# A hybrid attention and mixture-of-experts layer: another order of DVE in the attention ticks, the scatter put into the output, and block pairs for the three heaviest experts

## The chip, the cores and the metric

The kernel runs on one core of a Trainium2 chip. Its metric is the device time of one execution in microseconds (us); before the change the median of three runs is 1616.15 us (1615.32 to 1617.51). All arithmetic is in fp32. The program has 53886 instructions, written engine by engine in raw form: every engine has its own list of instructions in an order fixed by hand, and waits on named semaphores.

## The reference, cut to what matters

One transformer layer over 512 tokens of width 1024:

```python
mod = silu(c) @ w_ada + b_ada                      # six vectors: shift, scale, gate, twice
h = rms_norm(x, norm1_g) * (1 + sc1) + sh1
proj = h @ w_in                                    # columns for two attention groups
# group A: differential attention, 4 heads: a = softmax(q1 k1) - lam * softmax(q2 k2); a @ v; rms_norm per head
# group B: sparse attention, 8 heads: index scores = sum_h relu(iq_h . ik) * iw_h,
#          the 128 best keys of each query (top-k), softmax over them, @ latent, @ w_uv
x = x + g1 * (concat(A, B) @ w_out)
h2 = rms_norm(x, norm2_g) * (1 + sc2) + sh2
logits = h2 @ router_w + router_b                  # 32 experts, 4 per token, gates = softmax(top 4)
for each expert e, over its tokens:
    g = min(h2 @ w_gate[e] + b_gate[e], 7);  u = clip(h2 @ w_up[e] + b_up[e], -7, 7)
    y = (g * sigmoid(1.702 g) * (u + 1)) @ w_down[e] + b_down[e]
x = x + g2 * sum over a token's experts of gate * y
```

## The kernel before, in words

**Steps and ticks.** The projection runs in 24 steps (6 groups of columns times 4 tiles of 128 tokens). Steps 0 to 10 run by themselves; in steps 8, 9 and 10 TensorE puts one index-score product (`index_unit`, L806) between two projection matmuls (L795), ScalarE takes its ReLU (L614), and DVE adds it into the score tile `AM[i]` (`index_scores`, L1185 and L1187). Then come 55 *ticks* (`for n in range(NSTEP)`, the same loop on TensorE, ScalarE and DVE). Ticks 0 to 31 each hold one sparse head (key product L902, DVE masked max L1270, ScalarE exp L637, transposes L889, product with the latent, output L961, DVE scaling L1305). Ticks 32 to 47 each hold one differential head (two key products L914; DVE max L1278 to L1280; ScalarE exp L648; DVE combination "a", L1288 to L1291; transposes L889; value product L948; DVE scaling L1299). Ticks 0 to 38 also hold a third of a projection step each. From tick 38 on, `JOBS` adds the output projection (L859) of token tile i in ticks 38+4i to 41+4i, with its normalisation and transposes.

**Stages inside a tick.** TensorE works in tick n on unit n (key product), n-1 (transposes) and n-2 (value product). DVE before the change follows, in tick n: max of unit n, combination "a" of differential unit n-1, scaling of n-2 (n-3 for sparse heads), the head work of a projection step, two rounds of top-k, then the jobs.

**Top-k.** A round (`topk_round`) is a max of 8 (L1194) and a replacement (L1195) over `AM[i]`; 16 rounds for each of the token tiles 1, 2 and 3, 48 in all, in that order. Tile i must be done before tick 8i. Ten of them stand in steps 9 and 10, the other 38 in ticks 0 to 18, two each.

**The gate matrix.** Between step 10 and tick 0, DVE makes eight diagonal tiles (`DIAG`, L1257), TensorE turns them into a broadcast (L823), and ScalarE copies it (L624).

**Routing** makes tables: the tokens of each block of 32 slots, the number of blocks of each expert, and the order in which the experts run: positions 0 and 1 are fixed, then lighter and heavier experts alternate, the three heaviest at positions 3, 5 and 7.

**The expert loop** runs over 78 blocks of 32 token slots. TensorE does in a block the gate product (L1071, 32 matmuls of 256 columns), the up product in two halves (L1053, 2 x 32 matmuls of 128 columns), the transposes of gate (L1079) and up (L1063), the transposes of the next block's rows (`rows_in`, L1027) and the down product (L1093). ScalarE copies and takes the sigmoid (L710 to L716), DVE does bias, clip and product (L1509 to L1527), the scale and shift of the next rows, and the weighted result `yv` (L1544). GpSimd gathers the next rows (L451), copies `yv` into `ysb` (L489) and scatters that, with addition, into `acc_scratch` in HBM (L492). SP loads the 12 MB of each expert's weights into two sets of buffers, four pieces for each of gate, up and down; a piece is loaded when the last block of the expert two positions back has done with it (`gate_done`, `up_done1`, `down_done`). After the last scatter SP copies `acc_scratch` into `out` (L391).

## Time and profile before

| | before |
|---|---|
| median of 3 runs | 1616.15 us |
| the profiled execution, its own time | 1616.54 us |
| its span (first to last instruction) | 1614.7 us |
| TensorE matmul busy, share of the span | 1426.7 us, 88% |
| DVE busy | 591.7 us, 37% |
| ScalarE busy | 251.9 us, 16% |
| GpSimd busy | 324.4 us, 20% |
| HBM read, mean over the span | 462.11 MB, 297 GB/s |

1.8 us of the execution lie outside the span. The 40 slices of the page are 40.4 us each: the digits say how busy an engine is in tenths, `PEclk` is the clock granted to TensorE. Slices 0 to 11 are attention, 12 is routing, and from 13 on the expert loop runs, with the DMA engines near full from slice 13, but for four slices (15, 17, 19, 21) at 270 to 281 GB/s:

```profile
PE   5986879976777897999999999999999999988885
DVE  1146796444447221233333332223333323222221
PEclk8998999998896897999999999999999999998997
GB/s 367 308 215 105 53 53 1 1 53 17 14 161 239 375 416 415 270 412 277 412 281 412 280 410 407 402 412 402 402 410 410 411 412 412 411 412 416 411 414 133
```

### The profile page before, as it was taken

What the parts mean: (1) busy time and instruction counts of PE and PEld (TensorE: products, weight loads), DVE (VectorE), ACT (ScalarE), POOL (GpSimd) and SP (SyncE); (2) the same over time, 40 slices, a digit from 0 to 9 for tenths busy, and PEclk for the clock granted to TensorE, in tenths of its full rate; (3) what the DMA queues carried; (4) which work ended last, traced back from release to release, by engine and by line L of the source; (5) the groups of instructions that cost most, each with busy time, mean ns of one, the idle gap of its engine ahead of it and who ended that gap; (6) DMA issues with size and microseconds to landing.
All of it is one profiled execution on the core that took longest, in us unless ns stands there. A gap on an engine that the chain in (4) does not pass through costs nothing.

```text
span 1614.7 us, 53886 instructions
## 1 busy us (share of the span) xinstructions
PE 1426.7 (88%) x22298; PEld 903.2 (56%) x22299; DVE 591.7 (37%) x1778; ACT 251.9 (16%) x730; POOL 324.4 (20%) x510
## 2 busy tenths in 40 slices
PE   5986879976777897999999999999999999988885
PEld 2553445644444554666666666666666666655552
DVE  1146796444447221233333332223333323222221
ACT  2132334522210000111111111111111111110100
POOL 1200000000002221222223222322222322321221
PEclk8998999998896897999999999999999999998997
DMA  9852110010045999797979799999999999999994
GB/s 367 308 215 105 53 53 1 1 53 17 14 161 239 375 416 415 270 412 277 412 281 412 280 410 407 402 412 402 402 410 410 411 412 412 411 412 416 411 414 133
DMA packets 88507, 477.14 MB, mean 296 GB/s; under 512 B 10612, under 2 KB 21848, under 8 KB 39256
## 3 DMA queue, kind: packets, MB, share of 16 engines
q1 hardware_dynamic: 72480, 454.49, 68.7%
q0 software_dynamic: 15568, 21.79, 6.2%
q10 hardware_dynamic: 424, 0.43, 0.1%
q8 instruction: 19, 0.31, 0.1%
q14 instruction: 16, 0.13, 0.0%
HBM read 462.11 MB, written 16.65 MB: 297 GB/s over the span
## 4 chain that ended last, share of the span: by engine, by line
PE 57%; DVE 17%; DMA 17%; issue 3%; ACT 3%; SPq 1%; DVEq 0%; POOL 0%; POOLq 0%; ACTq 0%
PE psum L1093 15%; PE psum L1071 14%; DMA W<-w_down 13%; PE psum L1053 7%; PE psum L795 7%; PE psum L859 3%; DMA W<-w_up 2%; PE psum L1079 2%; DVE SMALL L1514 2%; DVE SMALL L1509 2%; ACT SMALL L714 2%; DMA W<-w_in 2%; DVE W L1195 2%; DVE SMALL L1194 1%; DVE SMALL L1512 1%
## 5 line engine op out<-in xcount | busy, mean ns | idle before, releaser
L1053 PE MATMUL psum<-W,SMALL 128*32 128x128 f32 x9984 | 339.4, 280 | 10.7 <-DMA W<-w_up 10.7
L1093 PE MATMUL psum<-W,SMALL 128*32 128x256 f32 x4992 | 312.3, 390 | 24.1 <-DMA W<-w_down 17.9
L1071 PE MATMUL psum<-W,SMALL 128*32 128x256 f32 x4992 | 288.5, 383 | 26.9 <-issue 24.4
L1053 PEld LDWEIGHTS psum<-W,SMALL 128*32 128x32 f32 x9984 | 279.7, 109 | 47.6 <-DMA W<-w_up 14.4
L1071 PEld LDWEIGHTS psum<-W,SMALL 128*32 128x32 f32 x4992 | 161.7, 111 | 145.3 <-issue 43.9
L1093 PEld LDWEIGHTS psum<-W,SMALL 128*32 128x32 f32 x4992 | 147.0, 111 | 138.2 <-DMA W<-w_down 25.1
L1509 DVE TENSOR_TENSOR SMALL<-psum,biasT 128x256 f32<-128x256 f32 x78 | 33.1, 425 | 456.8 <-PE psum L1079 456.8
L795 PE MATMUL psum<-W 128*128 128x512 f32 (+1 forms) x384 | 168.8, 574 | 2.6 <-DMA W<-w_in 2.6
L492 POOL DMA_INDIRECT acc_scratch<-SMALL,gidx x78 | 124.5, 1596 | 73.3 <-POOL SMALL L489 65.3
L710 ACT ACTIVATE SMALL<-psum 128x256 f32<-128x256 f32 x78 | 30.0, 385 | 671.5 <-PE psum L1071 671.5
L477 POOL COPY SMALL<-SMALL 128x256 f32<-128x256 f32 x78 | 31.2, 401 | 444.4 <-PE psum L1027 438.8
L795 PEld LDWEIGHTS psum<-W 128*128 128x128 f32 x384 | 73.3, 196 | 64.5 <-issue 55.3
L451 POOL DMA_INDIRECT SMALL<-xhat_scratch,gidx x81 | 87.8, 1084 | 72.3 <-POOL gidx L478 46.3
L1544 DVE SCALAR_TENSOR_TENSOR SMALL<-psum,tab,SMALL 128x256 f32<-128x256 f32 x78 | 37.8, 484 | 146.3 <-PE psum L1093 146.3
L1523 DVE TENSOR_TENSOR SMALL<-psum,biasT 128x128 f32<-128x128 f32 x156 | 45.5, 292 | 103.1 <-PE psum L1063 91.7
L889 PE MATMUL psum<-ident,W 128*128 128x128 f32 x120 | 24.0, 303 | 51.4 <-DVE W L1291 35.5
L489 POOL COPY SMALL<-SMALL 128x256 f32<-128x256 f32 x78 | 31.1, 398 | 181.1 <-DVE SMALL L1544 180.9
L421 POOL DMA_DIRECT2D acc_scratch<-W x1 | 0.6, 570 | 321.3 <-DVE W L1346 321.3
L859 PE MATMUL psum<-W 128*128 128x512 f32 x128 | 61.8, 635 | 0.0
L889 PEld LDWEIGHTS psum<-ident,W 128*128 128x128 f32 x120 | 14.8, 150 | 75.5 <-DVE W L1291 45.4
L1063 PE MATMUL psum<-ident,SMALL 128*128 128x128 f32 x156 | 51.5, 330 | 2.4 <-DMA W<-w_down 2.4
L1063 PEld LDWEIGHTS psum<-ident,SMALL 128*128 128x128 f32 x156 | 21.7, 139 | 51.3 <-issue 51.3
(258 smaller groups left out, 1292.2 us busy)
## 6 DMA issues: line engine op xcount, KB each, us to landing
W<-w_up SPq DMA_DIRECT2D x128, 1024.0 KB, 28.7
W<-w_gate SPq DMA_DIRECT2D x128, 1024.0 KB, 25.2
W<-w_down SPq DMA_DIRECT2D x128, 1024.0 KB, 23.5
W<-w_ada SPq DMA_DIRECT2D x12, 2048.0 KB, 13.4
W<-w_in SPq DMA_DIRECT2D x5, 2048.0 KB, 7.6
W<-w_out SPq DMA_DIRECT2D x1, 4096.0 KB, 13.1
W<-x SPq DMA_DIRECT2D x4, 512.0 KB, 15.1
W<-x SPq DMA_DIRECT2D x1, 2048.0 KB, 7.8
```

The costliest lines, as they stand in the source:

```text
L451: pool.indirect_dma_start(out=xg, out_offset=None, in_=xhat_dram, in_offset=bass.IndirectOffsetOnAxis(ap=gidx[:, 0:1], axis=0), bounds_che ...
L492: pool.indirect_dma_start(out=acc_dram, out_offset=bass.IndirectOffsetOnAxis(ap=gidx[:, 1:2], axis=0), in_=ysb, in_offset=None, bounds_che ...
L795: ins = pe.matmul(bank[n % 2][:, 0:w], hT[:, k, t * P:(t + 1) * P], WIN[:, ch % 2, k, 0:w], start=(k == 0), stop=(k == KT - 1))
L859: ins = pe.matmul(bank[(4, 0)[hf]], mixT[:, i % 2, k, :], WOUT[:, k, hf * 512:(hf + 1) * 512], start=(k == 0), stop=(k == KT - 1))
L889: ins = pe.transpose(bank[6][:, kb * P:(kb + 1) * P], P1[:, buf, kb * P:(kb + 1) * P], ident)
L1053: ins = pe.matmul(bank[2 + hf][BS * q:BS * q + BS, 0:P], xT[:, k % 2, k // 2, :], w, start=(k == 0), stop=(k == KT - 1))
L1063: pe.transpose(bank[(5, 1)[hf]][:, 0:P], usb[:, hf * P:(hf + 1) * P], ident) \
L1071: ins = pe.matmul(bank[0][BS * q:BS * q + BS, 0:DQ], xT[:, k % 2, k // 2, :], GATE[s][:, k, DQ * q:DQ * q + DQ], start=(k == 0), stop=(k = ...
L1093: ins = pe.matmul(bank[6][BS * q:BS * q + BS, 0:DQ], aT[:, 4 * hf + i, :], DOWN[s][:, k, DQ * q:DQ * q + DQ], start=(k == 0), stop=(k == K ...
L1509: tt(gc, bank[4][:, 0:DQ].rearrange("p (j s) -> p j s", j=KT), bgT[:, :, bass.ds(e, 1)].to_broadcast(q), ALU.add).then_inc(sem("loop_step" ...
L1523: tt(uc[:, hs, :], up, buT[:, hs, bass.ds(e, 1)].to_broadcast(q), ALU.add).then_inc(sem("loop_step"), 1)
L1544: stt(yv, bank[6][:, 0:DQ], tab[:, bass.ds(b, 1)], G2H, ALU.mult, ALU.mult) \
```

## The change

1. **DVE in the ticks.** In a differential tick, DVE combines unit n itself, not unit n-1, so it waits for ScalarE's exponentials of the same tick; and the head work and the top-k rounds now stand ahead of this and of the scalings of n-2 and n-3.
2. **Top-k rounds** are spread otherwise: one after each of the 16 index scores of steps 9 and 10, none at the end of these steps; two in ticks 0, 1, 2 and in every third tick after, one in the others.
3. **DIAG** is made on GpSimd, in another buffer, as soon as its vector is there.
4. **Scatter into the output.** `acc_scratch` is `out` itself. GpSimd scatters straight from `yv`; DVE waits for the earlier scatter's landing before it writes `yv` (`leave`). Empty slots are left out by the bounds check, where they had rows of their own. The starting value of token tile 0 is stored by GpSimd, behind its first gather. The copy at the end goes.
5. **Single blocks (`one`)**: the gate transposes stand in the middle of the first half of up, and the transpose of the up half 0 also waits for `gclip`. `usb` shares `gsb`'s buffer.
6. **Block pairs (`two`)** at positions 3, 5 and 7: the last 4 of each expert's blocks (routing keeps at least 3 blocks for these) run two at a time, up in matmuls of 256 columns, both blocks' gate products before both up products before both down products. ScalarE now has loops by expert as the others.

```diff
-        acc_dram = nc.dram_tensor("acc_scratch", (Q * T + P, DQ), F32, kind="Internal").ap()
+        acc_dram = out.rearrange("t (h d) -> (t h) d", h=Q)
...
-            for q in range(4):
-                sp.dma_start(out[q * P:(q + 1) * P, :],
-                             acc_dram[Q * q * P:Q * (q + 1) * P, :].rearrange("(t h) d -> t (h d)", h=Q)) \
-                    .then_inc(sem("out_stored"), 16)
...
+            pool.wait_ge(sem("mod_read"), 3)
+            for k in range(KT):
+                ins = pool.tensor_tensor(DIAG[:, k, :], ident, mod[:, 16 + k:17 + k].to_broadcast([P, P]), ALU.mult)
...
+            pool.wait_ge(sem("start_ready"), 1)
+            pool.dma_start(acc_dram[0:Q * P, :].rearrange("(p h) d -> p (h d)", h=Q), x2[:, 0, :]) \
+                .then_inc(sem("scattered"), 16)
...
-                pool.tensor_copy(ysb, yv).then_inc(sem("ysb_ready"), 1)
-                pool.wait_ge(sem("ysb_ready"), b + 2)
-                settle(pool, "pool")
                 pool.indirect_dma_start(out=acc_dram, out_offset=bass.IndirectOffsetOnAxis(ap=gidx[:, 1:2], axis=0),
-                                        in_=ysb, in_offset=None, bounds_check=Q * T + P - 1, oob_is_err=True,
+                                        in_=yv, in_offset=None, bounds_check=Q * T - 1, oob_is_err=False,
...
+            def two(s, loads, bs):
+                xs = (xT, xTB)
+                for n in range(2):
+                    pe.wait_ge(sem("xTb_ready"), bs[n])
+                    for k in range(KT):
+                        loaded("gate", s, k, loads)
+                        if k == 4:
+                            next_rows(b1) if n == 0 else turn_gate(0)
...
+                for n in range(2):
+                    for k in range(KT):
+                        loaded("up", s, k, loads)
+                        if k == 4:
+                            turn_gate(1) if n == 0 else turn_up(0)
...
+                next_rows(b2)
+                down(s, aT, bank[6], loads, b1, lambda hf, i: turn_up(1) if hf == 0 and i == 1 else None)
+                pe.wait_ge(sem("aT_ready1"), b2)
+                down(s, aTB, bank[5], loads, b2, lambda hf, i: None)
...
                 own(ins, "rel_used", m + 1)
+                if i >= 2:
+                    topk_round(*rounds.pop(0))
...
-                if n >= 9:
-                    for _ in range(5):
-                        topk_round(*rounds.pop(0))
...
-                if d := unit(n - 1, "diff"):
+                if S0 < s_ and s_ - 1 < NTR:
+                    (head_sums, head_scale, head_turn)[p_](s_ - 1)
+                for _ in range(2 if n < 3 or p_ == 0 else 1):
+                    if rounds:
+                        topk_round(*rounds.pop(0))
+                if d := unit(n, "diff"):
...
+            def leave(b, b1, ps):
+                dve.wait_ge(sem("down_done"), b1 * WQ + WQ - 1)
+                dve.wait_ge(sem("scattered"), b1 * 16)
+                stt(yv, ps[:, 0:DQ], tab[:, bass.ds(b, 1)], G2H, ALU.mult, ALU.mult).then_inc(sem("yv_ready"), 1)
...
+            def two(x_e, b):
+                b1, b2 = dve.snap(b + 1), dve.snap(b + 2)
+                n = dve.snap(b * 7 + 2)
+                dve.wait_ge(sem("xg_used"), b2)
+                scale_shift(n, xTB)
+                gate_act(x_e, b1, n + 1)
+                gate_act(x_e, b2, n + 3, bank[5], gcB)
...
+                leave(b, b1, bank[6])
+                leave(dve.snap(b + 1), b2, bank[5])
```

On DVE, in tick 44 (the first differential head of token tile 3, 512 keys wide; the tile before is 384 wide), before, the rows from the max of the unit to the scaling are:

```order
L1278 MEMSET psum 64x2x64
L1279 TENSOR_REDUCE SMALL<-psum 128x2
L1280 TENSOR_SCALAR SMALL<-SMALL 128x2
L1288 TENSOR_SCALAR SMALL<-SMALL 128x1
L1289 RECIPROCAL SMALL<-SMALL 128x2
L1290 TENSOR_TENSOR SMALL<-SMALL 128x1
L1291 SCALAR_TENSOR_TENSOR W<-W,SMALL 128x384
L1299 TENSOR_SCALAR W<-psum,SMALL 128x128
```

and now, in the same tick:

```order
L1395 MEMSET psum 64x2x64
L1396 TENSOR_REDUCE SMALL<-psum 128x2
L1397 TENSOR_SCALAR SMALL<-SMALL 128x2
L1410 TENSOR_SCALAR SMALL<-SMALL 128x1
L1411 RECIPROCAL SMALL<-SMALL 128x2
L1412 TENSOR_TENSOR SMALL<-SMALL 128x1
L1413 SCALAR_TENSOR_TENSOR W<-W,SMALL 128x512
L1421 TENSOR_SCALAR W<-psum,SMALL 128x128
```

The rows look alike, but the combination was 384 wide, that of the unit before, and is now 512 wide, that of the unit whose max stands just above it.

On DVE, in tick 4 (a sparse head; the two rows of 128x512 are the scaling step of the projection's heads), before:

```order
L1270 ISA W,SMALL<-psum,W 128x128
L1270 ISA SMALL 128x1
L1272 TENSOR_SCALAR SMALL<-SMALL 128x1
L1303 RECIPROCAL SMALL<-SMALL 128x1
L1305 TENSOR_SCALAR W<-psum,SMALL 128x64
L1231 TENSOR_TENSOR W<-W,SMALL 128x512
L1233 TENSOR_TENSOR W<-W,SMALL 128x512
L1194 MAX SMALL<-W 128x8
L1195 MATCH_REPLACE W<-SMALL,W 128x384
L1194 MAX SMALL<-W 128x8
L1195 MATCH_REPLACE W<-SMALL,W 128x384
```

and now:

```order
L1387 ISA W,SMALL<-psum,W 128x128
L1387 ISA SMALL 128x1
L1389 TENSOR_SCALAR SMALL<-SMALL 128x1
L1354 TENSOR_TENSOR W<-W,SMALL 128x512
L1356 TENSOR_TENSOR W<-W,SMALL 128x512
L1301 MAX SMALL<-W 128x8
L1302 MATCH_REPLACE W<-SMALL,W 128x384
L1425 RECIPROCAL SMALL<-SMALL 128x1
L1427 TENSOR_SCALAR W<-psum,SMALL 128x64
```

One of two rounds has left the tick, and the scaling that waits for TensorE's last product of the tick has moved to its end.

On TensorE, in the expert loop, one block before is:

```order
L1071 MATMUL psum<-W,SMALL 32x256 x32
L1053 MATMUL psum<-W,SMALL 32x128 x32
L1079 MATMUL psum<-ident,SMALL 128x128 x2
L1053 MATMUL psum<-W,SMALL 32x128 x16
L1063 MATMUL psum<-ident,SMALL 128x128
L1053 MATMUL psum<-W,SMALL 32x128 x16
L1027 MATMUL psum<-ident,SMALL 128x128 x2
L1093 MATMUL psum<-W,SMALL 32x256 x4
L1063 MATMUL psum<-ident,SMALL 128x128
L1093 MATMUL psum<-W,SMALL 32x256 x28
```

and a pair of blocks now, from its fourth group of matmuls on (L1176 is gate, L1186 up, L1152 and L1161 the transposes of gate and up, L1070 `rows_in`, L1094 down):

```order
L1176 MATMUL psum<-W,SMALL 32x256 x32
L1152 MATMUL psum<-ident,SMALL 128x128 x2
L1176 MATMUL psum<-W,SMALL 32x256 x16
L1186 MATMUL psum<-W,SMALL 32x256 x16
L1152 MATMUL psum<-ident,SMALL 128x128 x2
L1186 MATMUL psum<-W,SMALL 32x256 x32
L1161 MATMUL psum<-ident,SMALL 128x128 x2
L1186 MATMUL psum<-W,SMALL 32x256 x16
L1165 REGISTER_ALU
L1070 MATMUL psum<-ident,SMALL 128x128 x2
L1094 MATMUL psum<-W,SMALL 32x256 x4
L1161 MATMUL psum<-ident,SMALL 128x128 x2
```

The up product is 64 matmuls of 256 columns for two blocks, where it was 128 of 128 columns; the gate and up buffers are read for the last time earlier, seen from the end of the expert.

## Rows read from the trace of the kernel before

**Rows 1.** Windows: bounds; us, busy PE, PEld, DVE, ACT, POOL; PEclk, DMA share, GB/s.
```profile
146.00:158.00 12.00, 0.41 (x2) 0.34 (x2) 10.10 (x33) 2.25 (x6) 0.00 (x0) 0.63 0.00 0
174.00:273.00 99.00, 83.10 (x351) 48.69 (x350) 85.28 (x254) 36.77 (x122) 0.00 (x0) 1.00 0.12 43
333.00:443.00 110.00, 75.06 (x242) 44.23 (x241) 48.33 (x137) 26.48 (x72) 0.57 (x1) 0.86 0.08 30
526.00:627.00 101.00, 84.61 (x1532) 51.81 (x1532) 24.53 (x74) 8.14 (x24) 22.92 (x38) 0.85 1.01 403
627.00:937.00 310.00, 302.02 (x6263) 201.24 (x6263) 94.75 (x283) 32.56 (x96) 89.37 (x140) 1.00 0.87 342
937.00:1583.00 646.00, 607.45 (x12344) 396.29 (x12347) 190.55 (x570) 63.77 (x188) 180.75 (x286) 0.98 1.02 409
```

**Rows 2.** Timeline between step 10 and tick 0; idle time before it in brackets.
```profile
155.95 1.66 DVE L1257 TENSOR_SCALAR W<-ident,mod 128x128 f32<-128x128 f32 x8
157.66 3.79 PE L823 MATMUL psum<-W,SMALL 128*128 128x128 f32 x16 [11.59 <-DVE W L1257]
161.49 1.08 ACT L624 ACTIVATE W<-psum 128x512 f32<-128x512 f32 x2 [12.39 <-PE psum L823]
162.78 0.77 PE L902 MATMUL psum<-W 128*128 128x128 f32 x2 [1.33 <-issue]
```

**Rows 3.** Groups by line and form, DVE, 170 to 260 us: the rounds.
```profile
L1194 DVE MAX8 SMALL<-W 128x8 f32<-128x384 f32 x16 | 9.0, 560 | 0.4
L1195 DVE MATCH_REPLACE8 W<-SMALL,W 128x384 f32<-128x384 f32 x16 | 8.7, 543 | 0.0
```

**Rows 4.** Timeline, DVE: the max of ticks 3 and 24.
```profile
174.07 0.29 DVE L1270 CUSTOM_DVE_ANT_0 W<-psum,W 128x128 f32<-128x128 f32 x1
...
272.62 0.69 DVE L1270 CUSTOM_DVE_ANT_0 W<-psum,W 128x512 f32<-128x512 f32 x1
```

**Rows 5.** Timeline in tick 41, a differential head.
```profile
363.25 0.96 DVE L1279 TENSOR_REDUCE SMALL<-psum 128x2 f32<-128x768 f32 x1
364.44 0.58 ACT L648 ACTIVATE W<-psum,SMALL 128x384 f32<-128x384 f32 x1 [8.03 <-DVE SMALL L1280]
365.01 0.57 ACT L648 ACTIVATE W<-psum,SMALL 128x384 f32<-128x384 f32 x1
365.09 0.62 DVE L1291 SCALAR_TENSOR_TENSOR W<-W,SMALL 128x384 f32<-128x384 f32 x1
```

**Rows 6.** Waits, whole span: engine, line, releaser: us, times, longest.
```profile
PE psum L889 <- DVE W L1291: 35.5, 11, 5.5
```

**Rows 7.** Timeline, DVE: the last step of a token tile's job.
```profile
373.50 0.75 DVE L1346 TENSOR_SCALAR W<-W,SMALL 128x1024 f32<-128x1024 f32 x1 [1.85 <-ACT SMALL L518]
```

**Rows 8.** Timeline, PE: the first block of position 5, its up, the next block.
```profile
694.68 3.66 PE L1071 MATMUL psum<-W,SMALL 128*32 128x256 f32 x64 [0.46 <-issue]
707.37 3.64 PE L1071 MATMUL psum<-W,SMALL 128*32 128x256 f32 x64
710.82 2.02 PE L1053 MATMUL psum<-W,SMALL 128*32 128x128 f32 x64
```

**Rows 9.** Chain that ended last, in order of time: before position 4's block.
```profile
680.35 1.01 issue
```

**Rows 10.** Timeline, POOL and SP: scatter issue, what waits for landings, the end.
```profile
747.67 1.60 POOL L492 DMA_INDIRECT acc_scratch<-SMALL,gidx  x1 [0.89 <-POOL SMALL L489]
757.43 0.18 POOL L484 COPY gidx<-tabi 128x1 uint32 x1 [0.58 <-DMA acc_scratch<-SMALL,gidx]
1600.42 0.40 POOL L489 COPY SMALL<-SMALL 128x256 f32<-128x256 f32 x1 [1.99 <-DVE SMALL L1544]
1601.71 1.59 POOL L492 DMA_INDIRECT acc_scratch<-SMALL,gidx  x1 [0.90 <-DMA SMALL<-xhat_scratch,gidx]
1605.61 2.51 SPq L391 DMA_DIRECT2D out<-acc_scratch  x4
```

**Rows 11.** The page's section 3, queue of instructions.
```profile
q8 instruction: 19, 0.31, 0.1%
```

More of the change, by code:

```diff
@@ L38 @@
 MAXB = 96
+TWINS = 3
 ROUND = 12582912.0
@@ L355, in _ @@
             whole("down", 0, DOWN, 0)
-            for t in range(NT):
+            for t in range(1, NT):
                 sp.wait_ge(sem("start_ready"), t + 1)
@@ new lines, in bounds, with singles @@
+            def bounds(e):
+                return pe.value_load(cum[0:1, bass.ds(e, 1)], min_val=0, max_val=MAXB - 1), \
+                    pe.value_load(cum[0:1, bass.ds(e + 1, 1)], min_val=1, max_val=MAXB - 1)
+            def singles(s, loads, first, end):
+                with pe.Fori(first, end) as b:
+                    one(s, loads, pe.snap(b + 1))
+            for s in range(2):
+                singles(s, 16, *bounds(s))
+            with pe.Fori(1, 1 + TWINS) as pr:
+                loads = pe.snap((pr + 1) * 16)
+                singles(0, loads, *bounds(pr * 2))
+                first, end = bounds(pr * 2 + 1)
+                mid = pe.value_load(mids[0:1, bass.ds(pr * 2 + 1, 1)], min_val=1, max_val=MAXB - 1)
+                singles(1, loads, first, mid)
+                with pe.Fori(mid, end, 2) as b:
+                    two(1, loads, [pe.snap(b + 1), pe.snap(b + 2)])
@@ new lines, in bounds, with number @@
+            def bounds(e):
+                return dve.value_load(cum[0:1, bass.ds(e, 1)], min_val=0, max_val=MAXB - 1), \
+                    dve.value_load(cum[0:1, bass.ds(e + 1, 1)], min_val=1, max_val=MAXB - 1)
+            def number(e):
+                return dve.value_load(perm[0:1, bass.ds(e, 1)], min_val=0, max_val=NE - 1)
+            with dve.Fori(0, 2) as e:
+                x_e = number(e)
+                first, end = bounds(e)
+                with dve.Fori(first, end) as b:
+                    one(x_e, b)
@@ new lines, in _ @@
+            with dve.Fori(1, 1 + TWINS) as pr:
+                x_e = number(pr * 2)
+                first, end = bounds(pr * 2)
+                with dve.Fori(first, end) as b:
+                    one(x_e, b)
+                x_h = number(pr * 2 + 1)
+                start, end2 = bounds(pr * 2 + 1)
+                mid = dve.value_load(mids[0:1, bass.ds(pr * 2 + 1, 1)], min_val=1, max_val=MAXB - 1)
+                with dve.Fori(start, mid) as b:
+                    one(x_h, b)
+                with dve.Fori(mid, end2, 2) as b:
+                    two(x_h, b)
@@ L1548 @@
+            with dve.Fori(2 + 2 * TWINS, NE) as e:
+                x_e = number(e)
+                first, end = bounds(e)
+                with dve.Fori(first, end) as b:
+                    one(x_e, b)
 _ARGS = ["x", "c", "norm1_g", "norm2_g", "w_ada", "b_ada", "w_in", "w_out", "a_q_norm_g", "a_k_norm_g", "a_lambda",
```

288 lines of the change are left out of this document (178 added, 110 removed).

## The prediction, made before the changed kernel had run

> **What bounds the kernel now.** I read the windows first [rows 1], since the share of a busy engine means something else in each stage. In 146 to 158 us TensorE is idle while DVE works (10.1 of 12 us). In 174 to 273 us, ticks 3 to 23, DVE is busy 85.3 of 99 us and TensorE 83.1: DVE leads. From tick 24 to 37 TensorE leads. In 333 to 443 us, ticks 38 to 47, nobody is busy: TensorE 75 of 110 us, DVE 48, and the clock is down to 0.86. From 526 us on the loop runs: DMA-bound to 627 us (share 1.01), TensorE-bound to about 937 us (TensorE 302 of 310, DMA only 0.87), DMA-bound from there to 1583 us (1.02, 409 GB/s). Then the waits [rows 6] for who is late, and timelines for the links.
>
> The two halves hang on one another only by the time at which the loop starts, since weights of the first experts are requested by attention's end. So gains ahead of 526 us pass whole; in the loop only those before 937 us do; the rest are bounded by DMA.
>
> **DIAG and the end of step 10.** TensorE stands idle 11.59 us until DVE has done ten rounds' tail and 1.66 us of DIAG; then 3.79 us of matmuls, 1.08 us of copies, and tick 0 starts at 162.78 [rows 2]. Now DIAG is there early and the five rounds of step 10 have gone into the gaps of the index scores. Its matmuls can go at 146.1 and end at 149.9. ScalarE is next: it owes the head work of step 10, which hangs on DVE, and DVE's index scores end about a microsecond later, since each carries a round (estimated 0.98 us for 256 columns, by scaling [rows 3]) in a gap of nearly that size. That puts the copies at 150.4 to 151.5 and tick 0 at 151.7: **-11 us** (-8 to -13). GpSimd has nothing else then.
>
> **Ticks 0 to 23.** A round of 384 columns costs 0.56 + 0.54 + 0.09 and gaps, 1.26 us [rows 3]; one of 512, 1.55 by the same step. Ticks 3 to 23 took 98.5 us [rows 4] and held 32 rounds; now they hold 26. Six fewer are 7.6 us of DVE. Evened out, DVE's ticks for a tile of 384 are about 5.0, 4.4 and 3.7 us beside TensorE's 4.5, 4.9 and 3.6, and as the last wait of each tick (L1305, for TensorE) is now at its end, the two go in step: the larger of each pair. Summed over seven triples (11.4, 11.6, 12.9, 13.0, 13.7, 13.8, 13.8) that is 90 us: -8.5. TensorE's 83.1 us are the floor (-15); with half the evening lost it is -4. With 0.5 us in ticks 0 to 2: **-9 us**. Ticks 24 to 37 hold TensorE-bound sparse heads and short differential ones: 0.
>
> **Ticks 38 to 47.** In tick n TensorE waits up to 5.5 us for combination n-1, 35.5 us in 11 waits [rows 6], as DVE first takes the max of n [rows 5]. Now it has combination n-1 a tick early. What is late next is DVE itself, which stops for ScalarE: for 384 columns a max of 1.4 us (0.96 the reduction), two exponentials with their sums and latency 1.65 (0.58 and 0.57 the exponentials), combination 1.3 (0.62 its last) [rows 5], scaling 0.4: 4.9 us a tick, 4.1 for 256, 5.5 for 512. The tick of a tile's last job adds the head norm, 3.1 us, and the residual with its norm, 4.2 us, of which 1.85 is waiting for ScalarE before 0.75 of work [rows 7]. I followed the ten ticks, each engine in its order: DVE sums to 71 us, TensorE to 62, and they wait for each other in ticks 39, 43 and 47, right after the long ticks, since the key product needs the exponentials before. It comes to 81 us, with a low clock after these waits 83, against the 110 of [rows 1]: **-27 us**. Bounds: only the waits without their clock and with new ones of half their size, -18; TensorE's pace throughout, -40.
>
> **Ticks 48 on and routing**: two more small DVE operations in the chain (0.2 us), four more under TensorE's table product. The store of tile 0 is now queued on GpSimd behind `tabi` and the first gather, and SP's second set of weights waits for it: +0.5 us (0 to +2). **+0.5 us**.
>
> **Single blocks.** A block takes 12.7 us from gate to gate [rows 8]. Its down product waits some 0.15 to 0.27 us for DVE's chain behind the gate transposes; these now come 1 us earlier, though the sigmoid stays behind the copy of up, so about 0.5 us is won and the wait goes. 12 single blocks lie in the TensorE-bound stretch: **-2.4 us**. In the DMA-bound stretch about 0.8 us of idle DMA per pair of experts can go, and DMA writes less for empty slots: **-2.6 us** (0 to -6).
>
> **Pairs.** Up costs two groups of 2.02 us a block (and 3.6 a gate form) [rows 8]; with 256 columns as gate does it (3.45 net), -0.6. With the transposes joined and the wait gone a pair takes 23.4 instead of 25.3 us: six pairs, -11.6. Against that: each expert's loop is entered once more and turned once more. Such a border shows 0.46 us [rows 8] and 1.01 us [rows 9], and the third register load comes on top: 1.9 us for each of three experts, +5.7. And DVE, before it may write `yv` of the second block, waits for the landing of the first one's scatter: 757.4 minus 747.7 is 9.7 us with DMA loaded, 3.9 us at the quiet end [rows 10]. `yv` is ready 0.6 us after the first down, the scatter goes 0.7 later; the second scale and shift of the next pair then comes 11.3 us after the first down (loaded), or 6 (quiet); TensorE wants it at 7.5. Between the pairs of position 3 DMA is loaded (+3), at 5 and 7 it should just have gone quiet, since the pairs free gate and up early, 0 (+4 each if not). Sum **-3 us** (-9 to +8).
>
> The scatter's 128 KB took 3.9 and 9.7 us in these rows, and 2.5 times the quiet value is what makes the wait. The Trainium skill, page DMA: Bandwidth & Descriptors (Anatomy of one DMA), fits the time of a DMA from GpSimd as 2.0 us plus its bytes over 436e3 per us; for 128 KB that is 2.3 us, by which no pair would wait and this term would be -6. The trace differs from it in both states, so the trace decides.
>
> **The end.** The last scatter starts at 1601.71 behind a copy of 0.40; SP's copy starts at 1605.61 and the span ends at 1614.7 [rows 10]. Without both copies, the scatter starts 0.55 earlier and its landing is the end: -9.1 + 0.3 - 0.55: **-9.3 us**.
>
> **Sum.** -11 - 9 - 27 + 0.5 - 2.4 - 2.6 - 3 - 9.3 = -63.8. The profiled execution took 1616.54 us, 0.4 above the median: 1552.7 by it, 1552 beside the median.
>
> **Rivals.** *DVE takes the tick over.* DVE's waits for ScalarE may cost more than I allow, and in ticks 3 to 23 it may stay as late as now: -18 and -4 instead of -27 and -9: 1566. For it: DVE has 5.5 us a tick plus the long ones, near TensorE's work. Chance 0.17.
> *The pairs cost more than they save.* Waits in all three experts and dearer borders, +8 instead of -3, and nothing from single blocks: 1566; for it the 9.7 us, against it that DMA is quiet in the later pairs. Chance 0.10.
> *Code has to be fetched.* The loops now have six copies of the block on TensorE and four on DVE. The page shows 19 fetches of instructions, 0.31 MB in all [rows 11], too few for any in each of 78 blocks. If each entry into another copy now waited as long again as the dearer border, 1.01 us [rows 9], the 9 experts and 3 inner borders of the TensorE-bound stretch would cost 12 us: 1564. Chance 0.06. The Trainium skill, page Runtime: NRT & Kernel Launch (Instruction fetch mechanics), has it that a taken branch to code outside the fetched window makes the engine wait for a fetch. By that rule this rival holds where the copies no longer fit; the trace of before does not show a loop that big.
> *Everything goes.* The clock stays full in ticks 38 to 47 (-38), DVE evens out (-13): 1537. For it: 35.5 us of waits go with the low clock that they bring. Chance 0.17.
> *Slower.* `leave` chains every block to the scatter before it: from landing to landing DVE 0.5, GpSimd 0.8 to 1.3 and the landing. With 9.7 us that is 11 to 11.5 us, under the 12.4 of a block. If accumulating into `out` beside full DMA took from 11 us on, every block would be paced by it; from 12.5 us, 1.5 us a block over 78 blocks are 117, less 64: 1669. Against it: the same rows in the same memory. Chance 0.04.
> *It does little of what it says*, attention gains only DIAG's and the end: 1596. Chance 0.03.
>
> **Numbers.** Forecast 1552 with chance 0.43, its own range 1543 to 1561. Under 1532 and over 1575 I leave about 0.2 together. What can be told from no change is 0.2%, 3 us: faster 0.95, same 0.01, slower 0.04.
>
> **What would show it.** Tick 0's key product near 152 us; tick 24's max some 20 us earlier than 272.6; waits of the transposes L932 for DVE near 8 us in total, and 81 to 87 us for ticks 38 to 47; the loop's first down product of position 3 some 46 us earlier; pairs of 23.4 us with a gap in the second gate product at position 3; nothing behind the last scatter. I am wrong if DVE's waits for exponentials pace the ticks 24 to 37 too, or if `leave` shows waits of several us in single blocks.

## The result, and the profile after

The changed kernel takes 1575.73 us (median of four runs, 1572.99 to 1577.31) beside 1615.74 us for the kernel before on the same chip: a ratio of 0.9751, 95% interval 0.9732 to 0.977. That is 40 us faster, where 64 had been forecast, and 0.7 us outside the range of 1532 to 1575. The profiled execution took 1577.31 us, its span 1575.5.

The same stretches as in [rows 1], moved to where their work now stands: ticks 3 to 23, ticks 38 to 47, the loop while DMA is full, and the positions of the pairs. Columns are bounds; us; busy PE, PEld, DVE, ACT, POOL; PEclk, DMA share, GB/s.

```profile
165.50:250.50 85.00, 81.80 (x349) 49.12 (x348) 77.79 (x235) 36.30 (x122) 0.00 (x0) 1.00 0.14 49
310.50:396.00 85.50, 68.32 (x257) 39.76 (x256) 47.80 (x136) 25.57 (x73) 0.00 (x0) 0.92 0.10 37
478.00:580.00 102.00, 85.34 (x1552) 53.58 (x1556) 23.89 (x73) 7.46 (x24) 20.71 (x32) 0.87 1.00 404
580.00:836.00 256.00, 231.39 (x3976) 136.83 (x3972) 72.20 (x216) 22.53 (x72) 61.29 (x90) 0.96 0.85 333
```

Attention did what was hoped: TensorE fills 81.8 of 85 us in ticks 3 to 23 (83.1 of 99 before), and ticks 38 to 47 shrink from 110 to 85.5 us, with a granted clock of 0.92 in place of 0.86. The last row is the odd one. From 580 to 836 us DMA has room (0.85), so TensorE should be the bound, but it is busy only 231 of 256 us, where before it was busy 302 of 310 [rows 1].

When the loop starts is the place at which the two halves part. First TensorE's first gate product before, then after:

```profile
526.88 1.51 PE L1071 MATMUL psum<-W,SMALL 128*32 128x256 f32 x12 [2.01 <-issue]
```

```profile
478.48 1.93 PE L1120 MATMUL psum<-W,SMALL 128*32 128x256 f32 x16 [2.27 <-issue]
```

The loop starts 48.4 us earlier, the span ends 39.2 earlier. The end was to bring 9.3 more. So the loop has lost what it should have won. The page names where, in its groups and its queues (busy, mean ns; idle time and what ended it):

```profile
L1120 PE MATMUL psum<-W,SMALL 128*32 128x256 f32 x4224 | 250.7, 390 | 41.7 <-issue 39.4
L1176 PE MATMUL psum<-W,SMALL 128*32 128x256 f32 x768 | 46.7, 390 | 2.7 <-DVE SMALL L1616 2.7
L1655 DVE SCALAR_TENSOR_TENSOR SMALL<-psum,tab,SMALL 128x256 f32<-128x256 f32 x78 | 37.7, 483 | 199.6 <-PE psum L1094 151.6
q8 instruction: 51, 0.84, 0.2%
```

The gate product of single blocks (L1120) waits 39.4 us for nothing that the profile shows, and the queue that carries instructions has 51 transfers, where [rows 11] had 19. The gate product of pairs (L1176) hardly waits. The chain that ended last shows the places (start, us, what), here the pairs of positions 3 and 5 and what follows them:

```profile
604.47 6.92 DMA out<-SMALL,gidx
...
613.02 3.37 PE psum L1176 x32
...
634.66 7.14 issue
...
657.67 1.23 issue
...
719.79 7.16 issue
```

("issue" is time in which an engine waits for nothing that the profile shows.) Two kinds of stall: 10.2 us of chain behind the down product that ends at 602.85, through the landing of a scatter, to 613.02 at position 3, and twice over 7 us of issue. Most of the 10.2 us lies beside the gate product of the pair's first block: TensorE itself stands still for only 2.7 us of it (the wait of L1176 above). The other two stand at the same spot of their experts: the last down product of the expert with pairs is over, and TensorE goes back to the head of its loop over the heavy experts. Before, the same turn was 1.01 us [rows 9]. The gate product behind the turn is slow as well:

```profile
641.80 6.14 PE L1120 MATMUL psum<-W,SMALL 128*32 128x256 f32 x62 [7.14 <-issue]
```

That is 6.14 us for a product that takes 3.66 in the other blocks, and the clock is the reason: behind the idle stretch TensorE is granted 0.50, the lower of its two levels (1.2 in place of 2.4 GHz), from 640 to 646 us. One of the windows (columns as above):

```profile
642.00:644.00 2.00, 2.00 (x24) 0.89 (x20) 0.48 (x1) 0.00 (x0) 0.18 (x1) 0.50 1.02 426
```

DVE, meanwhile, waits in `leave` (L1655) for scatters to land, once for each pair:

```profile
DVE SMALL L1655 <- DMA out<-SMALL,gidx: 48.0, 6, 10.7
```

### The profile page after: what moved, and what is told of

It is laid out like the page before. It is cut to its first block, busy times and chain, and to the rows that moved or that the text cites. A ratio compares the mean times of both kernels' runs of the same rounds, so it can differ in the third digit from the quotient of the medians.

```text
span 1575.5 us, 52507 instructions
## 1 busy us (share of the span) xinstructions
PE 1413.3 (90%) x21530; PEld 881.3 (56%) x21531; DVE 590.2 (37%) x1775; ACT 242.5 (15%) x731; POOL 298.6 (19%) x440
## 4 chain that ended last, share of the span: by engine, by line
PE 66%; DMA 18%; DVE 9%; issue 3%; ACT 2%; SPq 1%; DVEq 0%; POOL 0%; POOLq 0%; ACTq 0%
PE psum L1094 16%; DMA W<-w_down 13%; PE psum L1132 13%; PE psum L1120 11%; PE psum L838 6%; PE psum L902 3%; PE psum L1186 3%; PE psum L1176 3%; DMA W<-w_up 2%; PE psum L1070 2%; PE psum L1113 2%; DMA W<-w_in 2%; PE psum L1105 1%; DVE W L1302 1%; DVE SMALL L1301 1%
## 5 line engine op out<-in xcount | busy, mean ns | idle before, releaser
L1094 PE MATMUL psum<-W,SMALL 128*32 128x256 f32 x4992 | 313.3, 393 | 21.8 <-DMA W<-w_down 21.7
L1132 PE MATMUL psum<-W,SMALL 128*32 128x128 f32 x8448 | 288.1, 280 | 4.8 <-DMA W<-w_up 4.8
L1120 PE MATMUL psum<-W,SMALL 128*32 128x256 f32 x4224 | 250.7, 390 | 41.7 <-issue 39.4
L1132 PEld LDWEIGHTS psum<-W,SMALL 128*32 128x32 f32 x8448 | 238.6, 109 | 36.4 <-DMA W<-w_up 7.6
L1094 PEld LDWEIGHTS psum<-W,SMALL 128*32 128x32 f32 x4992 | 149.0, 112 | 133.3 <-DMA W<-w_down 29.2
L1120 PEld LDWEIGHTS psum<-W,SMALL 128*32 128x32 f32 x4224 | 140.7, 113 | 145.5 <-issue 63.1
L498 POOL DMA_INDIRECT out<-SMALL,gidx x78 | 123.6, 1585 | 302.1 <-DVE SMALL L1655 276.8
L717 ACT ACTIVATE SMALL<-psum 128x256 f32<-128x256 f32 x66 | 25.4, 384 | 604.1 <-PE psum L1120 604.1
L486 POOL COPY SMALL<-SMALL 128x256 f32<-128x256 f32 x78 | 36.4, 467 | 416.3 <-PE psum L1070 414.9
L1655 DVE SCALAR_TENSOR_TENSOR SMALL<-psum,tab,SMALL 128x256 f32<-128x256 f32 x78 | 37.7, 483 | 199.6 <-PE psum L1094 151.6
L458 POOL DMA_INDIRECT SMALL<-xhat_scratch,gidx x81 | 91.5, 1129 | 71.1 <-POOL gidx L487 47.0
L1636 DVE TENSOR_TENSOR SMALL<-SMALL 128x256 f32<-128x256 f32 x78 | 33.2, 426 | 65.5 <-ACT SMALL L721 59.7
L1113 PE MATMUL psum<-ident,SMALL 128*128 128x128 f32 x132 | 43.4, 329 | 7.4 <-DMA W<-w_down 3.7
L1176 PE MATMUL psum<-W,SMALL 128*32 128x256 f32 x768 | 46.7, 390 | 2.7 <-DVE SMALL L1616 2.7
L1649 DVE SCALAR_TENSOR_TENSOR SMALL<-SMALL 128x128 f32<-128x128 f32 x156 | 45.7, 293 | 5.6 <-DVE SMALL L1647 0.2
L1113 PEld LDWEIGHTS psum<-ident,SMALL 128*128 128x128 f32 x132 | 18.3, 139 | 48.4 <-issue 48.4
## 6 DMA issues: line engine op xcount, KB each, us to landing
W<-w_out SPq DMA_DIRECT2D x1, 4096.0 KB, 12.6
```

What stands on the lines that cost most here:

```text
L458: pool.indirect_dma_start(out=xg, out_offset=None, in_=xhat_dram, in_offset=bass.IndirectOffsetOnAxis(ap=gidx[:, 0:1], axis=0), bounds_che ...
L498: pool.indirect_dma_start(out=acc_dram, out_offset=bass.IndirectOffsetOnAxis(ap=gidx[:, 1:2], axis=0), in_=yv, in_offset=None, bounds_chec ...
L1094: ins = pe.matmul(ps[BS * q:BS * q + BS, 0:DQ], a[:, 4 * hf + i, :], DOWN[s][:, k, DQ * q:DQ * q + DQ], start=(k == 0), stop=(k == KT - 1))
L1113: pe.transpose(bank[(5, 1)[hf]][:, 0:P], usb[:, hf * P:(hf + 1) * P], ident) \
L1120: ins = pe.matmul(bank[0][BS * q:BS * q + BS, 0:DQ], xT[:, k % 2, k // 2, :], GATE[s][:, k, DQ * q:DQ * q + DQ], start=(k == 0), stop=(k = ...
L1132: ins = pe.matmul(bank[2 + hf][BS * q:BS * q + BS, 0:P], xT[:, k % 2, k // 2, :], w, start=(k == 0), stop=(k == KT - 1))
```

## The experiments

Two theories for the loss. **F, code fetch:** TensorE's loop over the heavy experts holds two copies of the single block and one of the pair. Counted from the trace, a block is 262 matmuls and a pair 396, each with a weight load, so the loop has 920 where before's had 524. It is too long to be kept and is fetched anew at every turn. **L, landing:** the wait of DVE for the first scatter of a pair holds up all that DVE owes behind it.

### No pairs, and TensorE's code written out

`e1_unrolled` takes the turn away and keeps the pairs:

```diff
-            with pe.Fori(1, 1 + TWINS) as pr:
-                loads = pe.snap((pr + 1) * 16)
+            for pr in range(1, 1 + TWINS):
+                loads = (pr + 1) * 16
```

> TensorE's part of the three heavy experts is written out three times in a row; the code runs straight on and only the pairs and singles themselves loop. All else as in after. Theory F (code fetch): after's loop over these experts is too long to be kept, so each turn back to its head waits for code, 7.14 and 7.16 us in the two chains, and some 2.5 us more in the gate product behind each; without the turn these go, while the two gaps behind DVE (about 6 us together) stay: 1557 to 1562 us, and no issue gap over 2 us ahead of a gate product. Theory L (landing: the wait of DVE for the first scatter of a pair is what costs): the order of DVE and GpSimd is the same, so within 3 us of after, 1573 to 1577. Under F there are still as many fetches on the instruction queue as in after or more.

Measured 1570.96 us (1570.35 to 1571.29), ratio 0.9719 (0.9692 to 0.9746): 5 us faster than the changed kernel, where F had 14 to 19. Instructions are fetched 46 times (F had as many as the changed kernel's 51, or more), and no gate product waits over 2.3 us. But a new wait has come. TensorE's waits over the whole span (engine, line, releaser: us in total, times, longest):

```profile
PE psum L1120 <- issue: 23.7, 31, 2.3
PE psum L1113 <- issue: 13.4, 3, 4.9
```

L1113 is the transpose of up. It stands in the single block behind the pairs, and its timeline shows who is late:

```profile
640.59 0.48 DVE L1655 SCALAR_TENSOR_TENSOR SMALL<-psum,tab,SMALL 128x256 f32<-128x256 f32 x1 [10.72 <-DMA out<-SMALL,gidx]
...
643.76 0.42 DVE L1631 TENSOR_TENSOR SMALL<-psum,biasT 128x256 f32<-128x256 f32 x1 [2.68 <-issue]
...
644.61 0.45 PE L1113 MATMUL psum<-ident,SMALL 128*128 128x128 f32 x1 [4.62 <-issue]
```

DVE has sat 10.7 us in `leave`, then spends 2.7 us reading the next expert's bounds, and only then clips the gate (L1634), which `turn_up` waits for. "issue" on TensorE is here, I take it, a wait for a semaphore of DVE that the profile does not resolve; `e5_straight_free` below, in which DVE comes earlier, bears that out. The granted clock falls to 0.50 here too, from 645 to 650 us, so such a wait costs more than its own length. So both theories are half right: the landing was there all along, hidden behind the fetch.

`e2_singles` has no pairs at all: TensorE, ScalarE and DVE loop over all experts by single blocks, as before, with the new block, the new attention and the scatter into `out`:

```diff
-            for s in range(2):
-                singles(s, 16, *bounds(s))
-            with pe.Fori(1, 1 + TWINS) as pr:
-                ...
+            with pe.Fori(0, NE // 2) as pr:
+                loads = pe.snap((pr + 1) * 16)
+                for s in range(2):
+                    first, end = bounds(pr * 2 + s)
+                    singles(s, loads, first, end)
```

> After without pairs: TensorE, ScalarE and DVE loop over all experts by single blocks, with the two copies of the block in TensorE's loop that before had; the attention part, the order inside a block, and the scatter into out stay. The loss is in the loops of the three heavy experts by both theories (F: code fetch, L: landing wait between the blocks of a pair): ahead at position 3 by 48.4 us, 20 single blocks at 12.51 instead of 12.67 us give 3, what after gains behind position 9 is 12: 1552 us (1549 to 1556), faster than after by 24. 19 to 22 fetches on the instruction queue. Rival: the scatter into out itself slows the loop under full DMA load, wherever it is used: 1565 to 1575.

Measured 1551.46 us (1549.19 to 1553.45), ratio 0.9604 (0.9576 to 0.9632): faster than the changed kernel by 24 us, as expected to a microsecond. Its page has 19 fetches, and by its waits the gate product stands 24.7 us over 31 borders:

```profile
q8 instruction: 19, 0.31, 0.1%
```

```profile
PE psum L1100 <- issue: 24.7, 31, 2.6
```

The pairs and their loops cost 24 us; everything else of the change together wins 63 (1614.78 us was measured for the kernel before beside these runs).

### How long a loop may be

Both kernels do exactly `e2_singles`' work. `e3_four_copies` takes four experts a turn (four copies of the block), `e4_three_copies` gives the first block of each odd expert a copy of its own (three):

```diff
+            with pe.Fori(0, NE // 4) as pp:                     # e3_four_copies
+                for j in range(2):
+                    loads = pe.snap((pp * 2 + (j + 1)) * 16)
+                    for s in range(2):
+                        first, end = bounds(pp * 4 + (2 * j + s))
+                        singles(s, loads, first, end)
```

```diff
+                singles(0, loads, *bounds(pr * 2))              # e4_three_copies
+                first, end = bounds(pr * 2 + 1)
+                one(1, loads, pe.snap(first + 1))
+                singles(1, loads, pe.snap(first + 1), end)
```

> The same work as e2_singles, single blocks only, but TensorE's loop takes four experts a turn, so it holds four copies of the block, about twice the code of before's loop, every copy in use. F: such a loop is no longer kept; seven turns wait about 7 to 10 us each where TensorE is the bound, partly hidden where DMA is: 30 to 70 us over e2_singles, with fetches on the instruction queue through the whole loop (over 100 instead of some 20). Rival (length of the loop is of no account, only the pairs' own work is): as e2_singles within 3 us.

> The same work again, with three copies of the block in TensorE's loop (the odd expert's first block has its own), 1.5 times the code of before's loop. This places the size from which F holds: if three copies still fit, as e2_singles within 3 us with some 20 fetches; if not, fifteen turns wait, 60 to 150 us over e2_singles. Rival of F: as e2_singles.

Measured: four copies 1593.07 us (1592.33 to 1594.35), three copies 1552.61 us (1549.15 to 1554.6). So three copies (786 matmuls and as many weight loads) are kept, four (1048) are not, and the same work is 41.6 us longer. Of the four copies, the waits, the queue on the page, and a turn in the chain (cut at 640 us; the whole product takes 5.10):

```profile
PE psum L1100 <- issue: 64.8, 31, 7.8
```

```profile
q8 instruction: 93, 1.52, 0.4%
```

```profile
628.73 7.43 issue
636.15 4.01 PE psum L1100 x41
```

and the queue of the three copies:

```profile
q8 instruction: 21, 0.34, 0.1%
```

Against `e2_singles` the four copies have 40.1 us more of issue in seven turns, 5.7 each. They have 74 more fetches, fewer than the over 100 in all that were expected. Placed in time, 4 of the 74 come before the first turn (8 from the loop's start, where `e2_singles` has 4) and 70 in the seven turns, 10 each. Of the changed kernel's 32 more, 7 come before its first turn back, 21 behind its two turns back (11 and 10), and 4 with the loop that follows. F is shown, with no pair in sight. One thing changes along with the length: four copies also have four inner loops, three copies have two (the third stands outside a loop), and the changed kernel has three. That it is the length is argued from the fetches; no run holds the number of loops fixed. The Trainium skill, page Runtime: NRT & Kernel Launch (Instruction fetch mechanics), has it that TensorE's instruction memory holds 2048 instructions, is filled in blocks of 256, and that a taken branch to a target outside the current window of two such blocks forces a fetch before work goes on. A fetch before work goes on is what the trace shows; a window of two blocks (512 instructions) is not, as the turn over 1572 brings no stall. By matmuls and weight loads alone, three copies are 1572 instructions and four are 2096, on either side of 2048. The changed kernel's loop has 1840 and was not kept, so whoever plans by 2048 must leave room: between 1572 and 1840, waits and branches not counted, it already fails here.

### The two stalls, one by one and together

In `e5_straight_free` (on `e1_unrolled`) and `e6_loop_free` (on the changed kernel) `leave` of a pair's second block writes to the free buffer `gcB_` and waits for no landing; GpSimd scatters `yv` once more in its place. The traffic is the same, but the results of the second blocks are left out of the output:

```diff
-                dve.wait_ge(sem("scattered"), b1 * 16)
-                stt(yv, ps[:, 0:DQ], ...)
+                if dst is yv:
+                    dve.wait_ge(sem("scattered"), b1 * 16)
+                stt(dst, ps[:, 0:DQ], ...)
...
-                leave(dve.snap(b + 1), b2, bank[5])
+                leave(dve.snap(b + 1), b2, bank[5], gcB_)
```

> e1_unrolled (heavy experts written out on TensorE), and `leave` of a pair's second block writes to a buffer of its own and so doesn't wait for the landing of the first block's scatter. GpSimd scatters `yv` again in its place, so the traffic is the same and the second blocks' rows aren't the reference's. Theory FL (two stalls end at the same place, the head of the single block behind the pairs: TensorE waits for code, DVE for the landing, so taking away one alone shows only the difference): without both, the 13.4 us of L1113 and the 4 to 7 us inside position 3 go from e1_unrolled's 1571: 1550 to 1556. Rival (the stalls behind the pairs in e1_unrolled come from TensorE's or DVE's own code or register loads): DVE's 2.7 us of issue stay and with them most of the gaps: 1566 to 1571.

> After, with the loop over the heavy experts as it is and the landing wait of a pair's second block taken out as in e5_straight_free (same rows left out). FL: the code stalls of 7 and 2.5 us stay behind the pairs and cover what the landing cost there; only the gaps inside position 3 and behind position 7 go: 1567 to 1571, that is 5 to 9 us under after. If landing and code simply added up, it would win as much as e5_straight_free does from e1_unrolled, 15 to 20 us: 1556 to 1561.

Measured 1553.31 us (1550.52 to 1556.11) and 1568.96 us (1567.32 to 1570.18), both inside what FL had:

| TensorE's code | pairs wait for the landing | they don't |
|---|---|---|
| loop | 1575.73 (the changed kernel) | 1568.96 |
| written out | 1570.96 | 1553.31 |

Taking one stall away brings 4.8 or 6.8 us, taking both 22.4. From 550 to 860 us of `e5_straight_free` the transpose of up, at which TensorE waited 13.4 us, has nearly no wait left (the rest of the 17.7 us between the two runs is the wait inside position 3 and the slow clock behind the waits, as far as the rows tell):

```profile
PE psum L1113 <- issue: 1.5, 1, 1.5
```

In the chain of `e6_loop_free` the turns are still there:

```profile
632.81 6.97 issue
...
717.78 6.87 issue
```

`e7_straight_copy` does what `e5_straight_free` does, with the whole result: GpSimd copies `gcB_` to `yv` when the first scatter has landed.

```diff
+                if second:
+                    pool.tensor_copy(yv, gcB_).then_inc(sem("yv_in_place"), 1)
+                    pool.wait_ge(sem("yv_in_place"), b1)
```

> The same with the whole result: on e1_unrolled, `leave` of the second block writes to the free buffer gcB_ at once, and GpSimd copies it to `yv` when the first scatter has landed, 0.4 us before it scatters it. This is what pairs are worth with both stalls away: the pairs' own gain is 25.34 - 24.02 = 1.3 us for each of six, less some 1 to 1.5 us for the third entry at each of three experts, about 4: so 1547 to 1553, beside e2_singles' 1551. If the landing still reaches the single block behind the pairs (its `leave` waits for the second scatter), 1553 to 1557.

Measured 1553.14 us (1550.53 to 1557.25), ratio 0.9615 (0.9594 to 0.9636). In this form the pairs are worth nothing that can be told: `e2_singles` without them has 0.9604 (0.9576 to 0.9632). The time lies between the two that were expected, and the trace speaks for the second, in which a landing still reaches the single blocks behind the pairs. Two scatters land one behind the other after a pair:

```profile
628.87 9.29 DMA out<-SMALL,gidx
...
640.01 9.21 DMA out<-SMALL,gidx
```

and in its timeline `leave` of the second single block behind the pairs (L1680) waits for them, with DVE's loads behind it:

```profile
649.36 0.48 DVE L1680 SCALAR_TENSOR_TENSOR SMALL<-psum,tab,SMALL 128x256 f32<-128x256 f32 x1 [6.83 <-DMA out<-SMALL,gidx]
652.58 0.42 DVE L1655 TENSOR_TENSOR SMALL<-psum,biasT 128x256 f32<-128x256 f32 x1 [2.73 <-issue]
...
653.43 0.30 PE L1137 MATMUL psum<-ident,SMALL 128*128 128x128 f32 x1 [1.68 <-issue]
```

What pairs are worth with no such wait at all, no run with the whole result shows.

### The attention part

`e8_late_combination` puts one thing back in `e2_singles`, the tick in which DVE combines the softmaxes:

```diff
-                if d := unit(n, "diff"):
+                if d := unit(n - 1, "diff"):
```

> e2_singles with one thing undone in the attention ticks: DVE combines the two softmaxes of unit n-1 again in tick n, behind the max of n, as before. The prediction's mechanism for ticks 38 to 47 (TensorE waited for that combination) has it that these ticks get longer by what they had got shorter, 22 to 24 us: 1574 to 1577. Rival: the gain of these ticks came from what else was moved (rounds, head work), then within 5 us of e2_singles.

Measured 1577.38 us (1576.1 to 1579.5): 26 us over `e2_singles`, 2 to 4 more than the 22 to 24 from the traces. And TensorE's wait is back, with the very figures of [rows 6]:

```profile
PE psum L912 <- DVE W L1384: 35.5, 11, 5.5
```

`e9_rounds_back` puts the top-k rounds where they were (DIAG stays on GpSimd):

```diff
-                if i >= 2:
-                    topk_round(*rounds.pop(0))
...
+                if n >= 9:
+                    for _ in range(5):
+                        topk_round(*rounds.pop(0))
...
-                for _ in range(2 if n < 3 or p_ == 0 else 1):
+                for _ in range(2):
```

> e2_singles with the top-k rounds put back where before has them: five behind each of the steps 9 and 10, none in the index scores, two in each tick. DIAG stays on GpSimd. In the traces the start of the heads (tick 24's max) came 22 us earlier; of these DIAG can be 2 to 3. Theory: the rest is the rounds' placing, so 16 to 20 us over e2_singles: 1567 to 1572. Rival (TensorE paces the ticks 3 to 23 as soon as DVE has its new order): the rounds in the ticks cost nothing and only step 10's five come back, 6 to 8 us: 1557 to 1560.

Measured 1565.54 us (1563.51 to 1566.52), ratio 0.9701 (0.9683 to 0.972) beside 0.9604: 14.1 us by the medians, 15.7 by the ratios, under the 16 to 20 expected and far over the rival's 6 to 8. Of TensorE's waits from 150 to 300 us, first here, then in `e2_singles`, the product with the latent waits for DVE's scaling, the last thing DVE does for it in a tick:

```profile
PE psum L978 <- DVE W L1399: 14.4, 11, 2.4
```

```profile
PE psum L925 <- ACT W L630: 4.1, 1, 4.1
PE psum L978 <- DVE W L1398: 3.1, 4, 0.8
```

So the placing of the rounds is worth 11.3 us of TensorE's waits in the ticks. At the end of step 10 it costs TensorE nothing. The first key product of tick 0 starts at 150.20 us here and at 151.71 in `e2_singles`. The rounds that are put back make DVE late, not TensorE's start: tick 24's max comes at 261.51 in place of 249.20, 12.3 us later. Where the 2 to 3 us beyond that lie, no row shows.

### Fewer register loads

`e10_three_loads` lets TensorE read three bounds at once for two experts in place of two and two:

```diff
-                for s in range(2):
-                    first, end = bounds(pr * 2 + s)
-                    singles(s, loads, first, end)
+                first, middle = bounds(pr * 2)
+                end = pe.value_load(cum[0:1, bass.ds(pr * 2 + 2, 1)], min_val=1, max_val=MAXB - 1)
+                singles(0, loads, first, middle)
+                singles(1, loads, middle, end)
```

> e2_singles, TensorE reads three of an expert pair's bounds at once in place of two and two: one register load fewer per pair and none between the two experts. The borders show as 1.0 and 0.46 us of issue; if the loads are what they are, each pair loses about 0.4 us in the TensorE-bound stretch and nothing where DMA is the bound, 2 to 4 us in all: 1547 to 1550. Rival (the border is the loop's own turn and the first fetch of its code): 1551 as e2_singles.

Measured 1552.6 us (1551.19 to 1554.0), ratio 0.9623 (0.9608 to 0.9638): not faster, against the theory. In its chain the border at the turn has grown to more than it and the inner one were together (1.01 and 0.48 us in `e2_singles`):

```profile
628.02 1.76 issue
```

Three loads in a row cost more there than two and two apart. Why, no run shows.

The best kernel here is `e2_singles`: 0.9604 of the time before, 24 us under the changed kernel; `e4_three_copies` (0.9607) can't be told from it.

## Why the prediction was wrong, point by point

**DIAG and the end of step 10** (-11, tick 0 at 151.7). Tick 0's key product came at 152.71, so -10.1. What held it was what the text had named next, ScalarE's copies:

```profile
151.42 1.07 ACT L630 ACTIVATE W<-psum 128x512 f32<-128x512 f32 x2
...
152.71 0.77 PE L945 MATMUL psum<-W 128*128 128x128 f32 x2 [4.05 <-ACT W L630]
```

Of the two reasons given, DIAG's move is the one that counts: with the five rounds of step 10 put back (`e9_rounds_back`), tick 0 starts at 150.20, 12.6 us earlier than before. The rounds had held TensorE only because DIAG stood behind them on DVE.

**Ticks 0 to 23** (-9, from -4 to -15). Tick 24's max moved from 272.62 [rows 4] to the row below, -22.3, of which 10.1 were there at tick 0: -12.2. Ticks 0 to 2 got 1.4 us longer where half a microsecond was to be won (from the key product to tick 3's max, 11.3 us before, 12.7 now, up to 165.38); ticks 3 to 23 went from 98.5 to 85.0 us, -13.6 where -8.5 was forecast. TensorE's 83.1 us were the floor, and it got nearer to it than the middle. The 12.3 us of `e9_rounds_back` at tick 24 say that the placing of the rounds brought all of it.

```profile
250.33 0.69 DVE L1387 CUSTOM_DVE_ANT_0 W<-psum,W 128x512 f32<-128x512 f32 x1 [0.65 <-PE psum L945]
```

**Ticks 38 to 47** (-27, from -18 to -40). 110 us became 85.5: -24.5 by the windows, and undoing it costs 26. No transpose waits for DVE's combination any more. What is late next is ScalarE's exponential for the key products, and then, for the transposes that open the output projection (L890), a copy of ScalarE (L590) and DVE's residual (L1456). From 310 to 400 us TensorE waits:

```profile
PE psum L957 <- ACT W L654: 10.1, 2, 5.3
PE psum L890 <- ACT W L590: 3.8, 1, 3.8
PE psum L890 <- DVE W L1456: 3.3, 2, 1.9
```

**All ahead of the loop** was to be -46.5 and was -48.4 (what the three terms leave, -1.6, lies in the ticks from 24 to 37, from 48 on and in routing, for which +0.5 was forecast), and it went through: `e2_singles` has it whole in its time.

**Single blocks** (-2.4). From gate to gate a block takes 12.51 us by these rows, against 12.69 [rows 8]: about -2 over 12 blocks. For the DMA-bound stretch (-2.6, from 0 to -6) no row stands by itself: of the 63.3 us by which `e2_singles` is under the kernel before, some 48.4 lie ahead of the loop, 7.4 at the end, 4.3 are 24 blocks at 0.18, which leaves about 3.

```profile
835.97 3.64 PE L1120 MATMUL psum<-W,SMALL 128*32 128x256 f32 x64
...
848.48 3.64 PE L1120 MATMUL psum<-W,SMALL 128*32 128x256 f32 x64
```

**Pairs** (-3, from -9 to +8). This is the step that failed: the changed kernel is 24 us over the same kernel without pairs, and 22 over what its 12 blocks would take at before's pace. Its terms:

- A pair was to take 23.4 us in place of 25.3. It takes 24.02, by the rows below. Against before (2 x 12.69) that is 1.4 us a pair, 8.2 in all where 11.6 had been put down; against the new single block, 2 x 12.51 = 25.02, it is 1.0 a pair, 6 in all, and that is what pairs had to pay their borders from.

```profile
671.57 1.91 PE L1176 MATMUL psum<-W,SMALL 128*32 128x256 f32 x32
...
695.59 1.91 PE L1176 MATMUL psum<-W,SMALL 128*32 128x256 f32 x32
```

- The borders were priced at 1.9 us for each heavy expert. The inner ones are 1.23 us. The turn back, which two of the three experts have, is 7.14 us plus 2.5 in the gate product behind it at the low clock, near 10.
- `leave` was to wait at position 3 alone. It waited in all six pairs, 8.0 us each. For positions 5 and 7 I had taken the quiet landing of 3.9 us, from the end of the kernel. But the 9.7 us of [rows 10] were themselves taken at 747.67 us, in the stretch whose mean DMA share is 0.87 [rows 1] and in one of its slices with less traffic (counted from 0, as the slices are, these are 16, 18, 20 and 22); over those 9.7 us themselves the share was 0.96. Within a pair's own loop this matters little: TensorE waited 2.7 us at position 3, where +3 was forecast, and nowhere else. What the landing holds up is the first single block behind the pairs, which I had not followed: DVE comes to its bounds and its gate only when the landing is through.
- Both stalls stand at the same border, so in the changed kernel's own profile the landing hardly shows beside the fetch.

The rival *code has to be fetched* had the right mechanism with a wrong price and a poor chance (0.06). It was priced by the dearer border, 1.01 us an entry, while the stall comes at the jump back to the head of a loop, some 7 us twice. Nothing in the trace of before held such a stall, but its counts and the change together did say that one loop grows from 524 to 920 matmuls. An unknown cost per turn should have been bounded by more than the largest border seen. The sentence behind it, from the Trainium skill, page Runtime: NRT & Kernel Launch (Instruction fetch mechanics), said what such a stall is; the runs agree that a jump back to code that is no longer held costs a fetch.

**The end** (-9.3). From the last `yv` on before took 14.3 us (1600.42 to 1614.7, [rows 10]); now it takes 6.9, from these rows of the chain to the span's end at 1575.5. That is -7.4: the copies are gone as said, but from the start of the last scatter to the end it is 6.0 us, not 3.9 and 0.3. The landing is not what is longer: no DMA packet moves after 1573 us, and SyncE goes past its wait for the landing at 1573.26. What ends last is a DRAIN on GpSimd, recorded from 1569.66 for 5.60 us. Before, it was as long (1601.87, 5.66 us) and lay under SP's copy; the sum had left it out.

```profile
1568.11 0.50 DVE SMALL L1655
...
1569.55 1.54 POOL out L498
```

**The slower rival** (`leave` chains every block) did not come: in single blocks `leave` waits for TensorE, and all six waits for landings are the pairs'.

## What to carry to other kernels

Count the instructions of each engine's innermost *kept* loop before copying its body: more code in it can turn a border of 1 us into one of 7 to 10 us, and the page shows it as "issue" on that engine together with more transfers on the instruction queue. When a stall is found, ask what else waits at the same spot, as removing one of two that overlap shows only their difference (here 4.8 and 6.8 us alone, 22.4 together). And hold a new form against the others as they will be after the change, not as they are before it.

## What the hardware showed that I had not expected

- TensorE keeps a loop of 786 matmuls with their weight loads (1572 instructions) and does not keep one of 920 (1840) or 1048 (2096); waits and branches come on top and are not counted. A loop that is not kept is fetched again at every turn, in 10 or 11 transfers of 16 KB. Most of them come while the engine is already at work again, and the stall at the turn is about the same for both loops: 7.1 us for the one of 1840 instructions, 7.4 in the turn shown for the one of 2096.
- Straight code of the same length does not stall: `e1_unrolled` has 46 fetches, 7 for each further pass over the heavy experts, and no gate product that waits over 2.3 us. It is the jump back that costs, not the length.
- A stall of 7 us is paid twice: behind it the granted clock is 0.50 while the product starts, and a gate product takes 6.14 us (5.10 in `e3_four_copies`) in place of 3.66.
- A scatter with addition of 128 KB lands 5.9 to 6.9 us after its start where DMA's share meanwhile is 0.56 to 0.75, 8.7 to 9.8 us where it is 0.96 to 1.03, and 3.7 us at the end, where nothing else moves.
